# Adding the squares of the feed-forward's second norm on VectorE instead of TensorE

### What is the reference?

```python
def rms_norm(x, g):
    xf = x.astype(jnp.float32)
    y = xf * lax.rsqrt(jnp.mean(jnp.square(xf), -1, keepdims=True) + EPS)
    return (y * g.astype(jnp.float32)).astype(x.dtype)
...
        h = rms_norm(x, g_ffn_pre[l])
        u = causal_dwconv(h @ w_up[l], ffn_conv_w[l], ffn_conv_b[l])
        gt, up = jnp.split(u, 2, axis=-1)
        y = (jax.nn.gelu(gt) * up) @ w_down[l]
        x = x + rms_norm(y, g_ffn_post[l])
```

### What does the change do?

For three of the four norms behind the feed-forward (both halves of layer 0, the first half of layer 1), VectorE adds the eight squares one by one in float32, into the space of the other squares' buffer (SQX), and writes the last sum as bfloat16 into SQY. TensorE multiplies only this sum by MEAN. It does so after the first tile of the next up-projection, or, behind layer 0, between the b_x and the b_gate tiles of layer 1's input projection. No PSUM banks are held during the down product. ScalarE's squares wait for the adds in place of the matmuls.

```diff
+    SUM = SQX.rearrange("p a t -> p (a t)").bitcast(F32)
+    SUMMED = {("ffn_post", 0): (SUM, ("ffn_pre", 1))}
+    def summed(nm):
+        return nm[1:] in SUMMED or nm == (0, "ffn_post", 1)
+    def square_free(nm, c):
+        if c >= 2:
+            return [("added", nm, max(c - 2, 1))]
+        l, kind, h = nm
+        return [("full", ("norm", (l + 1, "mix_pre", 0) if (kind, h) == ("ffn_post", 1) else (l, *SUMMED[(kind, h)][1])))]
+    def add_squares(dve, nm, c):
+        acc = SUM if nm[1:] == ("ffn_post", 1) else SUMMED[nm[1:]][0]
+        new = SQY[:, c % 2, :]
+        for w in bk.due("dve", ("sq", nm, c), *([("sq", nm, 0), *square_free(nm, 0)] if c == 1 else [("added", nm, c - 1)])):
+            dve.wait_ge(*w)
+        dve.tensor_tensor(out=new if c == 7 else acc, in0=SQY[:, 0, :] if c == 1 else acc, in1=new, op=ALU.add).then_inc(
+            *bk.hit("added", ("added", nm, c)))
+    def pe_sum(pe, nm):
+        tile = ("norm", nm)
+        b, emptied = bk.open_tile(tile, 2)
+        for w in bk.due("pe", ("added", nm, 7), *emptied):
+            pe.wait_ge(*w)
+        for tq in range(2):
+            mm = pe.matmul(ps[b + tq], MEAN, SQY[:, 1, tbs(tq)], start=True, stop=True)
+        mm.then_inc(*bk.hit("full", ("full", tile)))
+    def pe_sum_side(pe, nm):
+        pe_sum(pe, nm)
+        yield
...
@@ act_y
-        slot, prev = bk.take("sqy", 2, (nm, oc))
-        for w in bk.due("act", ("full", tile), *[("sq_used", *key) for key in prev]):
+        if summed(nm):
+            sq, free = SQY[:, oc % 2, :], square_free(nm, oc)
+        else:
+            slot, prev = bk.take("sqy", 2, (nm, oc))
+            sq, free = SQY[:, slot, :], [("sq_used", *key) for key in prev]
+        for w in bk.due("act", ("full", tile), *free):
...
@@ pe_project
-                pe_tiles(pe, l, h, (("b_x", g, 4 + g), ("b_gate", g, 6 + g)))
+                pe_tiles(pe, l, h, (("b_x", g, 4 + g),))
+                if h == 0 and i == 0:
+                    pe_sum(pe, (l - 1, "ffn_post", 1))
+                pe_tiles(pe, l, h, (("b_gate", g, 6 + g),))
@@ TensorE, each layer
-                weave.add(pe_stat_y(pe, (l, "ffn_post", 0)), 1)
                 pe_down(pe, weave, l, 0)
+                weave.add(pe_sum_side(pe, (l, "ffn_post", 0)))
...
                 if l + 1 < NL:
-                    weave.add(pe_stat_y(pe, (l, "ffn_post", 1)), 1)
                     pe_down(pe, weave, l, 1)
-                    weave.finish()
@@ VectorE, each layer
                 run(dve_pre(dve, (l, "ffn_pre", 1)))
+                for c in range(1, 8):
+                    add_squares(dve, (l, "ffn_post", 0), c)
                 weave.add(dve_post(dve, (l, "ffn_post", 0), yf), 3, 4)
...
                     run(dve_pre(dve, (l + 1, "mix_pre", 0)))
+                    for c in range(1, 8):
+                        add_squares(dve, (l, "ffn_post", 1), c)
```

More of the change, by code:

```diff
@@ L34 @@
 W_IN_EXT = 2560
-SEMAPHORES = ["setup_sp", "setup_pool", "masks", "xin0", "xin1", "xin2", "xin3", "xin4", "xin5", "xin6", "xin7", "xin8", "sqv", "xst0", "xst1", "xre0", "xre1", "consts", "full", "sq", "rs", "h", "x",
+SEMAPHORES = ["setup_sp", "setup_pool", "masks", "xin0", "xin1", "xin2", "xin3", "xin4", "xin5", "xin6", "xin7", "xin8", "sqv", "added", "xst0", "xst1", "xre0", "xre1", "consts", "full", "sq", "rs", "h", "x",
               "y", "ynorm", "ws0", "ws1", "ws2", "ws3", "wv", "gw", "csn0", "csn1", "rope", "rot", "mv0", "mv1", "mv2", "mv3", "xf0", "xf1", "xf2", "vs", "vd0", "vd1",
@@ L419, in act_y @@
         nm = (l, kind, h)
-        slot, prev = bk.take("sqy", 2, (nm, oc))
-        for w in bk.due("act", ("full", tile), *[("sq_used", *key) for key in prev]):
+        if summed(nm):
[4 more added lines that the diff above has]
+        for w in bk.due("act", ("full", tile), *free):
             act.wait_ge(*w)
-        act.activation(out=SQY[:, slot, :], in_=pair(bk.bank(tile)), func=AF.Square).then_inc(*bk.hit("sq", ("sq", nm, oc)))
+        act.activation(out=sq, in_=pair(bk.bank(tile)), func=AF.Square).then_inc(*bk.hit("sq", ("sq", nm, oc)))
         for w in bk.due("act", *before):
```

### Where does the old version spend its time?

One profiled execution on the slowest core, in us unless ns is written; L12 is line 12 of the kernel. 1 busy time (PEld: TensorE's weight loads), 2 busy tenths in 40 slices (PEclk: granted clock), 3 DMA queues, 4 the chain that ended last, 5 costly groups with the idle time before them and its releaser, 6 DMA issues.

```text
span 2130.7 us, 34757 instructions; the slowest of 8 cores (2121.1 to 2130.7 us)
## 1 busy us (share of the span) xinstructions
PE 1961.0 (92%) x12512; PEld 937.7 (44%) x12512; DVE 1284.1 (60%) x1299; ACT 1166.5 (55%) x1581; POOL 497.0 (23%) x514
## 2 busy tenths in 40 slices
PE   5998888999989999999989978799998999999997
PEld 1444554454434444444434445545543444444443
DVE  4377684473569741987056759736443988069823
ACT  1444896765655523666233468867765564155532
POOL 1022121100024521544111212111000544034510
PEclk9999999999999999999999989999999999999999
DMA  9576336651035643566457663456201455435832
GB/s 230 95 141 147 86 83 175 93 85 20 1 50 75 94 76 49 109 112 115 74 94 169 124 139 94 161 103 109 40 1 15 70 90 79 75 58 107 149 74 79
DMA packets 148261, 199.16 MB, mean 93 GB/s; under 512 B 59520, under 2 KB 82304, under 8 KB 148096
## 3 DMA queue, kind: packets, MB, share of 16 engines
q0 software_dynamic: 66016, 114.34, 36.0%
q1 hardware_dynamic: 65184, 78.42, 12.2%
q10 hardware_dynamic: 16896, 4.20, 0.9%
HBM read 272.99 MB, written 20.97 MB: 138 GB/s over the span
## 4 chain that ended last, share of the span: by engine, by line
PE 67%; ACT 10%; DVE 9%; issue 7%; DMA 3%; SPq 2%; POOL 1%; DVEq 0%; ACTq 0%; POOLq 0%
PE psum L382 23%; PE psum L1555 11%; PE psum L371 6%; PE psum L1396 5%; PE psum L1371 5%; PE psum L1585 3%; PE psum L491 2%; PE psum L858 2%; ACT PP L940 2%; SPq L729 2%; PE psum L216 2%; PE psum L228 1%; PE psum L814 1%; DVE XA L344 1%; POOL G L1728 1%
## 5 line engine op out<-in xcount | busy, mean ns | idle before, releaser
L382 PE MATMUL psum<-HA,WS 128*128 128x512 bf16 x1408 | 310.5, 382 | 8.3 <-ACT RS L240 6.0
L382 PE MATMUL psum<-HB,WS 128*128 128x512 bf16 x1408 | 308.3, 379 | 7.7 <-DVE GT L1687 3.8
L1728 POOL TENSOR_TENSOR G<-GT,UU 128x1024 bf16<-128x1024 f32 x88 | 217.4, 2470 | 203.2 <-ACT GT L1662 125.9
L1683 DVE SCALAR_TENSOR_TENSOR GT<-psum,PAR,GT 128x1023 f32<-128x1023 f32 x88 | 112.5, 1278 | 234.6 <-ACT GT L1652 234.2
L423 ACT ACTIVATE SQY<-psum 128x1024 bf16<-128x1024 f32 x88 | 90.2, 1025 | 291.0 <-PE psum L1555 188.0
L1555 PE MATMUL psum<-G,WD 128*128 128x512 bf16 x1056 | 231.3, 379 | 0.0
L382 PEld LDWEIGHTS psum<-HA,WS 128*128 128x128 bf16 x1408 | 137.7, 98 | 177.0 <-issue 15.2
L382 PEld LDWEIGHTS psum<-HB,WS 128*128 128x128 bf16 x1408 | 136.0, 98 | 176.9 <-issue 15.3
L400 POOL DMA_DIRECT2D WS<-w_up x176 | 98.4, 560 | 455.6 <-PE psum L382 352.0
L1555 PEld LDWEIGHTS psum<-G,WD 128*128 128x128 bf16 x1056 | 103.4, 98 | 124.5
L371 PE MATMUL psum<-HA,WS 128*128 128x512 bf16 x512 | 125.5, 402 | 14.1 <-DMA WS<-w_in 4.4
(11 more groups left out here) (203 smaller groups left out, 3196.5 us busy)
## 6 DMA issues: line engine op xcount, KB each, us to landing
WS<-w_up POOLq DMA_DIRECT2D x176, 256.0 KB, 4.1
WD<-w_dn POOLq DMA_DIRECT2D x48, 352.0 KB, 4.6
WS<-w_in POOLq DMA_DIRECT2D x64, 256.0 KB, 5.3
VR<-vd SPq DMA_DIRECT2D x24, 512.0 KB, 5.0
XB<-xT SPq DMA_DIRECT2D x16, 512.0 KB, 12.2
WS<-w_out POOLq DMA_DIRECT2D x32, 256.0 KB, 4.6
WK<-w_mkv POOLq DMA_DIRECT2D x16, 512.0 KB, 10.3
X<-UPB SPq DMA_DIRECT2D x192, 33.8 KB, 2.2
```

Source lines behind the costliest of these rows:

```text
L382: mm = pe.matmul(ps[b + tq], WS[:, s, kc, :], rhs(kc, tq), start=kc == 0, stop=kc == 7)
L1683: dve.scalar_tensor_tensor(out=out[:, 1:HT], in0=psum[:, b * TB:b * TB + HT - 1], scalar=par(l, "ffn_conv_w", 3 * cc + 1), in1=out[:, 1:HT ...
L1728: pool.tensor_tensor(out=G[:, gc, :], in0=conv_buf(gc, 0), in1=conv_buf(gc, 1), op=ALU.mult).then_inc(*bk.hit("g", ("g", l, h, gc)))
```

### What were the times without the change?

| | before |
|---|---|
| time, median of 3 runs | 2238.39 us (2139.4 to 2264.23) |
| profiled execution, time | 2132.03 us |
| its span on the slowest core | 2130.7 us (cores: 2121.1 to 2130.7) |
| TensorE (PE) busy | 1961.0 us, 92% |
| VectorE (DVE) busy | 1284.1 us, 60% |
| ScalarE (ACT) busy | 1166.5 us, 55% |
| GpSimd (POOL) busy | 497.0 us, 23% |
| mean granted TensorE clock by core | 0.973 to 0.978 |
| chain that ended last | PE 67%, ACT 10%, DVE 9%, issue 7% |

### What was expected?

TensorE was taken to bound the down products, busy 78.87 of 79.00 us; 9.0 us from removed pairs and 3.5 behind layer 0, together about 12, gave 2238 - 12 = 2226 us, range 2114 to 2254.

### Did it help?

New time over old: 0.995, so faster.

Against the kernel before the change takes 0.995 of the time (95% interval 0.9934 to 0.9965). Of about 2139 us that is 10.7 us saved (7.5 to 14.1). The medians of 13 runs each, 2238.3 us after and 2247.72 us before, contain disturbed runs, which the ratio leaves out. The profiled execution took 2125.23 us, its span on the slowest core was 2123.8 us; on all cores 2112.6 to 2123.8 us.

What follows compares the result with a forecast made beforehand.

Steps and rivals of the forecast that it cites:

- The forecast was 9.0: Three down products: one norm matmul pair of eight stays, 7 x 0.43 = 3.0 us saved in each, 9.0 us in all.
- VectorE's seven adds cost nothing: Down product: seven new adds of about 1.22 us, 8.5 us, fit VectorE's idle time; only the last follows the product.
- The sum causes no stall: Behind layer 0: square and last add need about 2.3 us, 16 b_x matmuls cover 3.5, so TensorE should not wait.
- The gap behind layer 0 closes, the clock behind it recovers, and VectorE takes half of that back; 3.5 us remain: Layer 1's input projection: up to 4.7 - 0.43 us of gap and 2.6 of clock freed, half taken back, 3.5 counted.
- The clock was put at 2.6 us: Input projection behind layer 0: 64 matmuls take 16.46 us at clock 0.85, would take 13.8; 2.6 us freed.
- the forecast limit: Projection behind layer 0: root some 2 us later after the product, VectorE's scaling ahead of rope work takes back half.
- The way to a slower kernel: Layer 1 projection: VectorE's order delays rope tiles, half clock; 18.5 us lost against 12 saved, 2245 us; over 2% slower 0.03.

### Why was the prediction right, and where steps of it were off?

The main cause of the measured gain is the 21 pairs of norm matmuls that TensorE no longer runs. TensorE bounded the down products (78.87 of 79.00 us busy), a pair cost 0.43 us, and each of the three products fell from 79.0 to 75.97 us (the second without the gap behind it): 9.06 us together. The forecast was 9.0. With these adds alone, and the gap behind layer 0 put back and even lengthened by the last square and add, the kernel still took 0.9969 of the time before (0.9958 to 0.9981), 6.6 us less. With the new order alone, the last pair of the norm behind the first tile of the next projection and no adds, it took 0.9991 (0.9978 to 1.0004).

Point by point:

- *VectorE's seven adds cost nothing.* Right. Taken from an add of the same size, 1.22 us was expected; the trace has 1.225 us for the 21 in the mean. In layer 0's second product VectorE was busy for 15.75 of 79 us before and for 23.71 of 76 after, and no wait of TensorE in a product names it. The Trainium skill, page "VectorE: DVE Perf Modes", section on the TRN2 errata, gives a formula for a float32 add of two tensors, (N + 151) cycles at 0.96 GHz, by which 1024 elements take an estimated 1.224 us. This trace agrees, also where an operand is bfloat16.
- *The sum causes no stall.* Right. The 16 matmuls of the projection's first tile (b_x), put ahead of the sum, took 3.5 us, square and add were done before that, and the sum's pair followed at once.
- *The gap behind layer 0 closes, the clock behind it recovers, and VectorE takes half of that back; 3.5 us remain.* Near in size. The gap gave 4.62 us, where the forecast wrote 4.7 and its rows give 4.6. The projection behind it grew from 81.51 to 82.97 us, so 3.17 remain by the medians of the cores, and 2.3 by their means (81.5 to 83.8). Two things in the step were off.
  - The clock was put at 2.6 us and gave about half of that. TensorE's time in the projection outside its waits fell from 77.1 to 76.2 us, though the moved pair adds 0.43 to it; that makes some 1.3 us, an estimate from these medians. The slow stretch behind the gap is gone, but another came behind a later stop, and the mean granted clock of the projection rose only from 0.948 to 0.960.
  - The limit that takes the gain back was named as VectorE alone, whose scaling starts with the root and stands ahead of the rope work, the rotation of the query and key tiles. In size this was near: TensorE's waits inside the projection grew from 4.4 to 7.5 us, 3.1 where 3.5 had been taken off. But there are two limits of nearly one height, and the stop that shows is the other: 4.6 us on one core for weights, which are now asked for while the 1 MB load of the value weights still runs, and which land after 9.3 us instead of 4.0. With that load cut to an eighth the wait vanished, and the projection still took 82.85 us, as a wait of 5.5 us for VectorE came in its place. With half of the scaling left out it took 79.16 us, and only with both lowered 74.73. So the forecast limit was the one that held, and the weights stand 4 us behind it. The Trainium skill, page "DMA: Bandwidth & Descriptors", section "Issuing engines are not separate DMA queues", says that transfers run on the same 16 engines and interleave, whoever issues them. This trace does not decide whether they interleaved here: GpSimd issues both loads, and a tile that stood behind the large load in one queue would land late as well.
- *Nothing else moves.* This was left unsaid and was not quite so. The second up-projection of layer 0 took 1.66 us longer in the profiled execution, and 0.1 to 1.3 longer in four variants that keep the change's code there. The short wait for held banks is gone, a later wait grew from 2.1 to 3.1 us, and the clock fell more often behind it: on 25 of the 40 cores of these five profiles, against 2 of 16 with the code of before. The cores on which it stayed at 1.00 took 163.2 us, no longer than before, and the others 165.6. So the growth goes with the clock. That the longer wait is what brings the clock down fits these counts and was not shown, since the run meant to test it, with one wait more, had that wait one tile too early.

The sum came to 12 us (9.0 and 3.5, which make 12.5), the ratio gives 10.7 (7.5 to 14.1). Of the forecast time of 2226 us only this difference can be judged: it was taken off a median of three timings that lie 125 us apart, and that the median after, 2238.3 us, lies within the range says little, as that scatter set the range. The way to a slower kernel, a projection at half clock, did not come: the clock of the projection's first 23 us was 0.88 to 0.93 over the cores before and 0.85 to 1.00 after.

### What carries over to other kernels?

Where the bounding engine multiplies chunk after chunk by one constant matrix only to add the results up, the chunks can be added first on an engine that has time there, and the bounding engine pays for one such product instead of eight; the gain can be read ahead of time from the beat of the chunks. Closing a gap is worth less than its length when the stage behind it has a start of its own: ask from which moment its slower engine and its transfers begin to run. A wait that is taken away and replaced by another of the same length hints at two limits, and lowering each alone and then both shows which is the higher. A term of the clock is won only if no later stop takes its place.

### What did the runs show of the hardware?

In layer 0's second up-projection, with one wait of TensorE of about 3.1 us (on 37 of the 40 cores; a little shorter on three), the granted clock of the first 45 us was 0.92 to 0.96 on 25 of 40 cores of five profiles and 1.00 on the others. With waits of 0.9 and 2.1 us in its place it was below 1.00 on 2 of 16 cores, and with waits of 4.6 and 1.5 us on all eight. The same stage took 165.6 us where the clock fell and 163.2 where it did not.

A weight tile of 256 KB that landed 4.0 us after its issue took 9.3 us when it was asked for while a load of 1 MB, issued by the same engine, was under way.

An add of two tiles of 128 x 1024 on VectorE into float32 took 1.225 us whether its operands were float32 or bfloat16.
